# Hyena / mLSTM inference step on 8 cores: folds of the value spectra parted, gate round trips issued by ScalarE, two pieces of ScalarE's work moved ahead of a SiLU

### What does this kernel compute?

```python
def _hyena(u, p):
    u = _dwconv1d(u, p['hy_conv_w'], p['hy_conv_b']).astype(F32)
    x0, x1, v = jnp.split(u, 3, axis=-1)
    v = v * x1
    k = _hyena_kernel(L, *p['hy_filt'])
    n = 2 * L
    y = jnp.fft.irfft(jnp.fft.rfft(v, n=n, axis=1) * jnp.fft.rfft(k, n=n, axis=0)[None], n=n, axis=1)[:, :L]
    return (y + p['hy_bias'] * v) * x0

def _mlstm(u, g, p, C0, n0, m0):
    qk = jax.nn.silu(_dwconv1d(u[..., :2 * D_ML], p['ml_conv_w'], p['ml_conv_b']))
    ...
    i_f, f_f, i_b, f_b = jnp.split(g, 4, axis=-1)      # the gates, 16 columns of x @ w_in
    h_f, ... = _mlstm_scan(q, k, v, i_f, f_f, ...)     # chunks of 128 tokens; cumulative sums and maxima
    h_b, ... = _mlstm_scan(reversed ...)               # of the gates inside a chunk, and from chunk to chunk
    ...

def _layer(x, mod, p, C0, n0, m0, rows):
    h = _rmsnorm(x, p['norm_mix_w']) * (1 + scale_m) + shift_m
    proj = h @ p['w_in']
    y_hy = _hyena(proj[..., :3 * D_HY], p)
    y_ml, C, n, m = _mlstm(...)
    x = x + gate_m * (jnp.concatenate([y_hy, y_ml], axis=-1) @ p['w_out'])
    ...                                                # then the gated feed-forward part with a 3x3 convolution
```

### What does the change do?

- `multiply` takes over the first two of the six operations of `fold` (the subtraction and the addition that finish the product), and counts a new semaphore `multiplied` before them. The load of the next filter spectrum waits for `multiplied` instead of `folded`, and is issued ahead of the store of the last folded spectrum.
- The fold of spectrum 1 stands behind the combination of sums 4 (item 14) instead of sums 3 (item 12).
- The two DRAM round trips of the gates are issued by ScalarE, behind its copy of sums 5 (item 14) and of sums 7 (item 16), instead of by SyncE. The VectorE parts of the gates that feed them move: the scans from item 12 to item 14 before its taps, the chunk starts from item 14 to the end of item 15.
- In the key items ScalarE's odd copy stands ahead of the wait for the taps and the SiLU, and the squares of the strip behind the centre tap of item 16 instead of at the start of item 17.
- SyncE's store of item 15 stands behind the load of the strip's tokens, and the last folded spectrum is stored ahead of item 17.

```diff
--- before.py
+++ after.py
@@ -513,6 +513,7 @@
         odd = ph.sem("odd_copied")
         read = ph.sem("sums_read")
         folded = ph.sem("folded")
+        multiplied = ph.sem("multiplied_by_kernel_spectrum")
         spectrum_out = ph.sem("spectrum_out")
         step_sem = ph.sem("dve_step")
         ada_in = [ph.sem(f"ada_in{i}") for i in range(ADA_RING)]
@@ -765,7 +766,7 @@
                     sp.wait_ge(gated, CH)
                     sp.dma_start(by_two(ks)[:, 0:2], dram["kt_prompt"]).then_inc(k_in, 16)
                 else:
-                    sp.wait_ge(folded, kt + 1)
+                    sp.wait_ge(multiplied, kt + 1)
                     sp.wait_ge(spec_out[kt % 2], 32)
                     sp.dma_start(ks[:], dram["kt"][kt]).then_inc(k_in, 16)
 
@@ -784,26 +785,6 @@
                     sp.dma_start(gate_bias[:], io["b_gate"].broadcast_to([P, GATES])).then_inc(gate_inputs_in, 16)
                     for d in range(2):
                         sp.dma_start(m0[ROWS_OF[d], :], io["state_mlstm_m"][0, 0, d].rearrange("(h o) -> h o", o=1)).then_inc(gate_inputs_in, 16)
-                if n == TURN_GATES + 2:
-                    sp.wait_ge(gate_max, 1)
-                    for d in range(2):
-                        last = (P - 1) * (1 - d)
-                        for i, src in enumerate((g_max, g_b)):
-                            sp.dma_start(dram["chunk_ends"][i, d].rearrange("(p o) -> p o", o=1), src[DIRS[d], last:last + 1])\
-                              .then_inc(gate_out, 16)
-                    sp.wait_ge(gate_out, 16 * ENDS)
-                    for d in range(2):
-                        for i in range(2):
-                            sp.dma_start(ends[ROWS_OF[d], i, :], dram["chunk_ends"][i, d].rearrange("(h c) -> h c", c=NT))\
-                              .then_inc(chunks_in, 16)
-                if n == TURN_GATES + 4:
-                    sp.wait_ge(starts_made, 1)
-                    for d in range(2):
-                        sp.dma_start(dram["chunk_starts"][d].rearrange("(h c) -> h c", c=NT), starts[ROWS_OF[d], :])\
-                          .then_inc(gate_out, 16)
-                    sp.wait_ge(gate_out, 16 * (ENDS + STARTS))
-                    for d in range(2):
-                        sp.dma_start(start[DIRS[d], :], dram["chunk_starts"][d].rearrange("(p o) -> p o", o=1)).then_inc(chunks_in, 16)
 
             def load_constants(e):
 
@@ -841,34 +822,36 @@
                     load_constants(1)
                     load_constants(2)
                 if n == 10:
+                    load_spectrum(0)
                     store_spectrum(-1)
-                    load_spectrum(0)
                 gate_transfers(n)
                 if n == 16:
 
                     sp.wait_ge(sums_done, 9)
                     sp.dma_start(early["x_in"][:], io["x_strip"].rearrange("k p t -> p k t")).then_inc(x_loaded, 16)
                     sp.dma_start(early["consts"][:], io["strip_tables"]).then_inc(back_in, 16)
+                    store(15)
                     sp.wait_ge(spectrum_out, 16 * 4)
                     load_strip_spectrum(sp, mem, dram, 0, back_in)
                     sp.dma_start(early["prompt_spectrum"][:], dram["yp"]).then_inc(back_in, 16)
-                if kind(n) in ("tokens", "k"):
+                if n == 17:
+                    store_spectrum(3)
+                if kind(n) in ("tokens", "k") and n != 15:
                     store(n)
                 if n == 16:
 
                     weights_ready(sp, len(units) - 1)
                     for i in range(2):
                         sp.dma_start(*unit_place(mem, io, i)).then_inc(strip_in, 16)
-                if n == 15:
+                if n == 16:
+                    sp.wait_ge(starts_made, 1)
                     for d in range(2):
                         sp.dma_start(io["new_m"][0, 0, d].rearrange("(h o) -> h o", o=1), after[ROWS_OF[d], NT - 1:NT])\
                           .then_inc(mem["outputs_out"], 16)
-                if n == 17:
-                    store_spectrum(3)
                 if n in (11, 13, 15):
                     kt = (n - 11) // 2
+                    load_spectrum(kt + 1)
                     store_spectrum(kt)
-                    load_spectrum(kt + 1)
             sp.wait_ge(gate_out, 16 * (ENDS + STARTS))
             sp.wait_ge(spectrum_out, 16 * 4)
             sp.wait_ge(strip_in, 16 * 2)
@@ -1127,6 +1110,29 @@
                         act.wait_ge(folded, max(1, j // 2))
                     nc.scalar.activation(by_two(tiles(j // 2)[0])[:, 2 * (j % 2) + 1, :], ps[:, 7, :], ACT.Copy).then_inc(odd, 1)
 
+            def chunk_ends_across():
+
+                act.wait_ge(gate_max, 1)
+                for d in range(2):
+                    last = (P - 1) * (1 - d)
+                    for i, src in enumerate((g_max, g_b)):
+                        act.dma_start(dram["chunk_ends"][i, d].rearrange("(p o) -> p o", o=1), src[DIRS[d], last:last + 1])\
+                           .then_inc(gate_out, 16)
+                act.wait_ge(gate_out, 16 * ENDS)
+                for d in range(2):
+                    for i in range(2):
+                        act.dma_start(ends[ROWS_OF[d], i, :], dram["chunk_ends"][i, d].rearrange("(h c) -> h c", c=NT))\
+                           .then_inc(chunks_in, 16)
+
+            def chunk_starts_across():
+
+                act.wait_ge(starts_made, 1)
+                for d in range(2):
+                    act.dma_start(dram["chunk_starts"][d].rearrange("(h c) -> h c", c=NT), starts[ROWS_OF[d], :]).then_inc(gate_out, 16)
+                act.wait_ge(gate_out, 16 * (ENDS + STARTS))
+                for d in range(2):
+                    act.dma_start(start[DIRS[d], :], dram["chunk_starts"][d].rearrange("(p o) -> p o", o=1)).then_inc(chunks_in, 16)
+
             def gate_exponents(n):
 
                 step = Chain(act, gate_act)
@@ -1151,6 +1157,8 @@
                 u = items[n][2]
                 if items[n][0] == "block":
                     convolution(n, 0)
+                    if n == TURN_GATES + 5:
+                        chunk_starts_across()
                 elif items[n][0] == "tokens":
                     convolution(n, 0)
                     convolution(n, 1)
@@ -1164,8 +1172,6 @@
                         on = slice(32 * side, 32 * side + 2)
                         nc.scalar.activation(ada_rows[on, :], ps[on, 6, :], ACT.Copy).then_inc(ada_copied, 1)
                 if n == len(items) - 1:
-                    act.wait_ge(x_loaded, 16)
-                    nc.scalar.activation(early["squares"][:], early["x_in"][:], ACT.Square).then_inc(x_squared, 1)
                     act.wait_ge(x_sums, 1)
                     nc.scalar.activation(early["root"][:], ps[:, 0, 0:NX], ACT.Sqrt, scale=1.0 / D, bias=mem["eps"][:, 0:1]).then_inc(x_roots, 1)
                 act.wait_ge(product_done, n + 1)
@@ -1193,12 +1199,18 @@
                     if k != "x1":
                         wait_stage_free(act, n)
                     nc.scalar.activation(target(n), product_at(n), ACT.Identity, scale=w[1], bias=bias).then_inc(center_done, 1)
+                    if n == 16:
+                        act.wait_ge(x_loaded, 16)
+                        nc.scalar.activation(early["squares"][:], early["x_in"][:], ACT.Square).then_inc(x_squared, 1)
                     if k == "k":
+                        convolution(n, 2)
+                        if n == TURN_GATES + 3:
+                            chunk_ends_across()
                         act.wait_ge(conved, count(n, *CONV))
                         nc.scalar.activation(stage_of(n), stage_of(n), ACT.Silu).then_inc(silued, 1)
                 if n == 13:
                     split_constants_hi(4)
-                if constants_first(n):
+                if constants_first(n) and k != "k":
                     convolution(n, 2)
                 if next_unit is not None:
                     split_unit_hi(next_unit)
@@ -1254,6 +1266,7 @@
                 step.do(tt(t[:, 2], ps[:, 6, :], kb, ALU.mult))
                 step.do(tt(t[:, 3], ps[:, 7, :], ka, ALU.mult))
                 dve.sem_inc(read, 1)
+                dve.sem_inc(multiplied, 1)
                 step.do(tt(v[:, 0], t[:, 0], t[:, 1], ALU.subtract))
                 step.do(tt(v[:, 1], t[:, 2], t[:, 3], ALU.add))
                 dve.sem_inc(folded, 1)
@@ -1278,13 +1291,13 @@
                 step.do(tt(t[:, 4:8], va, kb, ALU.mult))
                 step.do(tt(va, va, ka, ALU.mult))
                 step.do(tt(vb, vb, ka, ALU.mult))
-
-            def fold(at_):
-
-                t, x = tiles(at_)
-                va, vb = x[:, 0:4], x[:, 4:8]
+                dve.sem_inc(multiplied, 1)
                 step.do(tt(va, va, t[:, 0:4], ALU.subtract))
                 step.do(tt(vb, vb, t[:, 4:8], ALU.add))
+
+            def fold(at_):
+
+                t, x = tiles(at_)
                 first, second = x[:, 0:8:2], x[:, 1:8:2]
```

(20 more changed lines are left out.)

### What did one profiled run look like?

The page is one execution under the profiler, slowest core; times in us unless marked ns, Lnnn a source line. Parts: engine busy times, 40 slices in busy tenths (PEclk is TensorE's granted clock), DMA queues, the critical chain, the costliest instruction groups (busy, mean ns, idle before and its releaser), DMA issues. The chain is left out here.

```text
span 725.0 us, 10070 instructions; the slowest of 8 cores (712.2 to 725.0 us)
## 1 busy us (share of the span) xinstructions
PE 641.6 (88%) x4057; PEld 577.6 (80%) x4057; DVE 393.5 (54%) x879; ACT 206.4 (28%) x335; POOL 163.2 (23%) x142
## 2 busy tenths in 40 slices
PE   4698995999999999996866598899977999999996
PEld 1244995867689899995765498899977999999995
DVE  3477637731123334969074824555764688888312
ACT  3455794322122323241001425210022222222001
POOL 2332495720202022313000102725100001111000
PEclk9998996999999999998987799859989899999999
DMA  5999043858921054250145948997126366766850
GB/s 158 329 334 288 22 184 125 278 188 274 304 62 59 1 164 163 81 167 0 44 128 156 281 155 213 303 297 225 59 88 217 112 205 222 229 208 196 255 160 33
DMA packets 74278, 126.25 MB, mean 174 GB/s; under 512 B 5133, under 2 KB 62197, under 8 KB 68599
## 3 DMA queue, kind: packets, MB, share of 16 engines
q1 hardware_dynamic: 73795, 125.56, 54.9%
q10 hardware_dynamic: 436, 0.04, 0.0%
HBM read 110.30 MB, written 15.29 MB: 173 GB/s over the span
## 5 line engine op out<-in xcount | busy, mean ns | idle before, releaser
L2431 PE MATMUL psum<-strip_squares,strip_weights 128*128 128x180 f32 (+1 forms) x896 | 146.3, 327 | 4.7 <-DVE strip_squares L2786 4.2
L2431 PEld LDWEIGHTS psum<-strip_squares,strip_weights 128*128 128x128 f32 x896 | 144.5, 195 | 5.7 <-issue 4.4
L260 PE MATMUL psum<-head_big_hi,w_hi 128*128 128x256 f32 (+3 forms) x386 | 103.6, 336 | 4.4 <-POOL head_big_lo L667 4.4
L2803 DVE SCALAR_TENSOR_TENSOR strip_conv_acc<-psum,par,strip_conv_acc 128x120 f32<-128x120 f32 (+1 forms) x352 | 92.3, 339 | 19.6 <-ACT strip_conv_acc L2637 19.6
L262 PE MATMUL psum<-head_big_lo,w_hi 128*128 128x256 f32 (+3 forms) x386 | 100.3, 327 | 0.0
L264 PE MATMUL psum<-head_big_hi,w_lo 128*128 128x256 f32 (+3 forms) x386 | 100.1, 327 | 0.0
L260 PEld LDWEIGHTS psum<-head_big_hi,w_hi 128*128 128x128 f32 x386 | 67.2, 191 | 17.3 <-issue 13.6
L264 PEld LDWEIGHTS psum<-head_big_hi,w_lo 128*128 128x128 f32 x386 | 67.0, 191 | 4.3
L262 PEld LDWEIGHTS psum<-head_big_lo,w_hi 128*128 128x128 f32 x386 | 67.0, 190 | 4.2
L883 POOL TENSOR_TENSOR w_lo<-w_raw,w_hi 128x2048 fp32r<-128x2048 f32 (+1 forms) x7 | 33.7, 4810 | 104.0 <-ACT w_hi L1091 104.0
L2416 POOL TENSOR_TENSOR strip_gated<-strip_conv_acc 128x144 f32<-128x144 f32 x22 | 10.3, 490 | 157.5 <-DVE strip_conv_acc L2803 157.5
(11 more groups left out here) (361 smaller groups left out, 1051.3 us busy)
## 6 DMA issues: line engine op xcount, KB each, us to landing
strip_weights<-ffn_w_up SPq DMA_DIRECT2D x22, 1024.0 KB, 6.5
later_ada<-ada_w SPq DMA_DIRECT2D x16, 1024.0 KB, 9.0
filt_ada<-ada_w SPq DMA_DIRECT2D x8, 1024.0 KB, 13.7
w_raw<-w_in SPq DMA_DIRECT2D x8, 1024.0 KB, 7.1
strip_weights<-ffn_w_down SPq DMA_DIRECT2D x8, 1024.0 KB, 6.2
strip_weights<-w_in SPq DMA_DIRECT2D x6, 1024.0 KB, 10.7
rownorm_x<-x_sample SPq DMA_DIRECT2D x8, 512.0 KB, 7.5
scratch_kt<-kt_spec SPq DMA_DIRECT2D x4, 1024.0 KB, 3.9
```

Of the source, the lines that this page charges most:

```text
L260: ins = nc.tensor.matmul(out, wh, x_hi(k, i), start=begin, stop=False)
L2431: ins = nc.tensor.matmul(out, weight_block(u, k, j), x_of(k), start=first and k == 0, stop=last and k == n - 1)
L2803: ins = stt(out=out, in0=strip_grid(up_bank(n))[:, r0 + dy:r1 + dy, 1 + dx:1 + dx + OWN_W], scalar=tap_weight(i, loc, t), in1=out, op0=ALU ...
```

### What were the times without the change?

| | |
|---|---|
| time before | 724.97 us, median of 2 runs (724.31 to 725.62) |
| the profiled execution | 727.15 us; span of its slowest core 725.0 us (cores 712.2 to 725.0 us) |
| PE busy | 641.6 us (88%) |
| PEld busy | 577.6 us (80%) |
| DVE busy | 393.5 us (54%) |
| ACT busy | 206.4 us (28%) |
| POOL busy | 163.2 us (23%) |
| DMA | 126.25 MB, mean 174 GB/s |

### What did the forecast say?

It took the head to be bound by a ring between TensorE, ScalarE and VectorE: 7.2 + 5.1 + 9 + 5 = 26.3 us, plus 4 us to 30 us, less 2 us for meeting transfers, giving 697 us, range 684 to 713 us.

### Did it help?

The kernel now needs 3.1% less time.

| | kernel before | changed kernel |
|---|---|---|
| device time | 727.0 us, median of 10 (lowest 724.31) | 704.58 us, median of 12 (lowest 699.61) |
| ratio, same chips | 1 | 0.9691, 95% interval 0.9663 to 0.9719 |

The change makes the kernel 3.1% faster, about 22 us. PE is busy 633.9 us (90%), DVE 396.6 us (57%), ACT 206.0 us (29%), POOL 162.7 us (23%).

What follows compares the result with a forecast made beforehand.

Steps and rivals of the forecast that it cites:

- one ring of waits: In the head, TensorE makes the next Fourier sums only after ScalarE copied and VectorE combined the last; 32.1 us standing still.
- four waits of TensorE: TensorE's standstills in the changed part of the head, 32.1 us in all, of which 26.3 us were to come back.
- transfers that meet: Transfers that the change makes coincide; 2 us taken off the forecast gain.
- First wait: TensorE waits for the combination of sums 4, behind a fold and the gate scans; all 7.2 us to come back.
- Second wait: TensorE waits for the combination of sums 5, behind the chunk ends for which VectorE idled; all 5.1 us to come back.
- Third wait: TensorE waits for the combination of sums 6, delayed by a late spectrum store; about 9 of 11.0 us to come back.
- Fourth wait: TensorE waits ahead of the sums of squares; about 5 of 8.8 us back, item 16's taps still gating the bank.
- Clock: Products after two of the waits took 0.41 instead of 0.28 us; 2 us back per stretch, 4 us together.
- The warning that ScalarE, held for 28 us, gives everything back: Both trips and issues hold ScalarE before its SiLU and centre tap; if TensorE waits it out, about 728 us.
- Everything behind moves with the end of the head: Work behind the head is a chain starting with the head's end, so the head's gain carries through in full.

### Why was the prediction right in direction and too large in size?

I forecast 697 us, 28 us below the kernel before, with 684 to 713 us as the range. Measured were 704.58 us against 727.0 us, ratio 0.9691 (0.9663 to 0.9719), 22 us. The time lies in the range.

**The main cause.** VectorE no longer waits for the gate values' round trip through DRAM ahead of a combination that TensorE needs, and folded spectrum 1 is stored ahead of that trip instead of behind it. Before, VectorE idled 16.4 us in item 14 for the trip, and folded spectrum 1, finished at 336.9 us, was issued for its store only at 359.4 us. The end of that fold and the issue of the store, core 1 of the kernel before:

```profile
335.65 1.22 DVE L1290 TENSOR_TENSOR hyf_third_spectrum<-hyf_cross 128x1024 f32<-128x1024 f32 x1
...
359.38 0.47 SPq L778 DMA_DIRECT2D scratch_ys<-hyf_third_spectrum  x1
```

Now the chunk starts, VectorE's work on what the trip brings, come behind the combinations of sums 5 and 6, and the store goes out right behind the fold. The kernel before with this part alone took 700.21 and 704.63 us on a chip where it takes 723.13 and 730.30 us unchanged. By die (the median over the slowest core of each die, cores 0 to 3 or 4 to 7, at its usual clock) it is 718.1 us before, 698.8 us with this part alone and 696.5 us with the whole change, so the part brings 19.3 of 21.6 us. Putting only VectorE's half back into the changed kernel cost 7.4 us (9.9 us by die).

ScalarE's order, the odd copies and the strip's squares ahead of the SiLU, matters only beside the rest. With it put back into the changed kernel the time was 707.1 us, beside 697.4 and 696.0 us for two kernels on the same chip that kept it. But the kernel with the first part alone had the old order too, and everything else of the change together brought only 2.3 us on top. The worths of the parts do not add up, since they act on one ring of waits.

**Step by step.** The forecast summed four waits of TensorE on core 1, 7.2, 5.1, 11.0 and 8.8 us, of which 26.3 us were to come back, and 4 us of clock, less 2 us for transfers that meet.

- *First wait, 7.2 us, by parting the folds around the next combination.* The wait went away as forecast, but its worth was mis-sized: end to end it is about nothing. With the folds in one piece again the kernel took 696.0 us, beside 697.4 us for one with parted folds and the trips on SyncE. TensorE waited 4.8 to 6.5 us again for that combination, and the third wait shrank to at most 4.9 us. A wait early in a ring is slack for what comes later.
- *Second wait, 5.1 us, behind the chunk ends.* Right: it is gone in every core's trace.
- *Third wait, 9 of 11.0 us.* This step failed on the cores that set the time. In one profile of the changed kernel, of an execution of 703.11 us, the wait is 2.0 to 3.5 us on half of the cores, about as forecast, and 7.1 to 11.8 us on the other half. In the other profile, of 713.04 us, it is 10.9 us on core 1, so 0.1 us came back there instead of 9. I had blamed what would be left on ScalarE being held by the trip. That was the wrong engine: with the trips back on SyncE the wait was still 7.7 to 11.4 us on four cores. The store of folded spectrum 1 (1024 KB) lands 8.0 to 15.7 us after its issue on those cores instead of 4.2 us, and VectorE waits for its buffer. Without the 4-byte writes of the chunk ends, issued 3.6 us behind it, it lands in 4.2 or 4.3 us on all cores and the wait is 2.3 to 4.2 us. The 2 us taken off for transfers that meet were this effect, mis-sized: the meeting cost about 9 us of this wait. End to end it is worth less, since the kernel without those writes took 694.8 us, 1 to 3 us less than two kernels with them on the same chip.
- *Fourth wait, 5 of 8.8 us.* Right on core 1, where 3.1 us are left, and on all cores of the profile of 703.11 us (2.7 to 3.1 us), with VectorE's taps as the releaser, as argued. On core 0 of the other profile 7.6 us are left, because VectorE waited 4.61 us for the store of folded spectrum 2.
- *Clock, 4 us.* Too small. In the stretch of the sums TensorE was busy 77.2 us instead of 81.4 us, at a mean granted clock of 0.93 instead of 0.87. Up to the output projection it was busy another 5.4 us less, at 0.92 instead of 0.87, and 0.9 us less behind that, which I had not counted: 10.5 us in all. TensorE's idle time of the first stretch had fallen from 31.6 to 14.8 us.
- *The warning that ScalarE, held for 28 us, gives everything back.* It did not come true. (By its own terms it ends at 725.0 - 26.3 + 28 = 726.7 us, not at 728.) ScalarE was held 21.5 us for the first trip alone on core 1, and moving the trips to SyncE gave nothing that the runs can resolve (ratio 0.967, against 0.969 for the changed kernel). Its work behind the trip, a SiLU and a centre tap, was over at 365.4 us, when VectorE was busy with a fold until 366.5 us. The slack is small: where the store landed in about 4 us, VectorE did wait for that centre tap, 5.84 us with the folds in one piece and 7.37 us with ScalarE's order put back.
- *Everything behind moves with the end of the head.* Only roughly. In the profile of 703.11 us cores 0 and 1 are 11.6 us apart behind the sums of squares and 21.8 us at the end; why is open.

On core 1 the span fell from 725.0 to 697.1 us, by 27.9 us, almost the 28 us forecast. That is luck: the waits fell from 32.1 to 15.1 us, by 17.0 us instead of 26.3 us, and the clock gave back 10.5 us instead of 4 us. Core 0 fell from 719.7 to 681.2 us, by 38.5 us. But the metric is the slowest core. Before, all eight lay within 712.2 to 725.0 us; in the profile of 703.11 us half of them lie at 679 to 684 us and half at 691 to 701 us, and only the second half is measured. The forecast took one core for all of them.

Why it is one core of each pair that lands late is argued, not shown. The Trainium skill says on its page "HBM Reference" (Specifications) that the two cores of a pair share one domain of HBM and its bandwidth. The profiles fit that: one core of each pair lands later than its neighbour (15.7 against 4.2 us on cores 0 and 1, 15.0 against 4.2 us on 4 and 5), and in the other profile of the same kernel it was core 1 with 15.7 us against core 0 with 4.3 us, so it is no fixed core. No run shows that the sharing is the reason. The Trainium skill adds on its page "DMA: Bandwidth & Descriptors" (Specifications) that below 512 B a transfer becomes a read-modify-write; that 4-byte writes are what does the harm is shown by the run without them, how they do it by none. Nor are they the only thing that makes this store late: in the kernel before, where it was issued behind the trip and beside other transfers, it landed after 7.9 to 18.7 us on all eight cores.

### What carries over to other kernels?

When several waits of the busiest engine stand in one ring, don't add them up: find what each would be if the others were gone, since removing an early one can hand its time to a later one, and here 7 us removed were worth nothing. Put the wait for a long round trip behind all the work that others need, on the engine that consumes it and on the queue that issues it; which engine issues it mattered little here, as long as nothing that others need soon stands behind the trip on it. And on eight cores read each term on every core: a gain that half of the cores get is not in the metric.

### What did the runs show of the hardware?

- Four transfers of 4-byte elements to DRAM, 0.1 KB each, took 8 to 21 us from the first issue until they had landed. A 1024 KB store issued 3.6 us ahead of them landed after 8 to 17 us instead of 4.2 to 4.8 us, on one core of each pair. Issued 6.8 us ahead of them it landed in 4.2 or 4.3 us on seven cores and 7.1 us on one, and issued 9.6 to 10.7 us ahead in 3.8 us on all eight.
- On core 1, 1.02 MB of the 1.05 MB of that store were moved within 3.6 us of its issue, yet it counted as landed only after 15.7 us.
- The issue of these four small transfers usually took 1.5 to 1.7 us, but 7.06 us on core 1 and 7.88 us on core 5 of the profile of 713.04 us. A late store does not explain that: on core 7 of the same profile and core 0 of the other the store was as late (15.7 us), and the issue took 1.72 and 1.56 us. With ScalarE's order put back it took 4.7 and 4.2 us on cores 1 and 3, where the store had already landed.
